# The second expert table's 32 row tiles, gathered and multiplied in reverse order

## The chip, the cores and the metric

The kernel runs as one launch on all 8 cores of a Trainium2 chip. Each core computes 32 of the 256 tokens and reads all weights for itself; the cores don't talk to each other. The metric is the device time of the launch in microseconds, which is that of the slowest core. Cores 0 to 3 are one die, 4 to 7 the other.

## What is computed

One layer of an encoder: a token-mixing part (pooling, attention, gates, an output projection, a layer norm), and then the part that the change touches, PEER retrieval. For each token and each of 8 heads it picks 16 of 16384 experts, takes their rows of two tables, and weighs the second by what the first gives:

```python
ids = jnp.take_along_axis(cidx, pos, axis=-1)      # 16 experts a head, best first
gates = jax.nn.softmax(vals, axis=-1)
ug = jnp.take(u_tab, ib, axis=0)
vg = jnp.take(v_tab, ib, axis=0)
h = jnp.einsum('td,tkd->tk', xb, ug)
a = (jax.nn.gelu(h.astype(jnp.float32), approximate=False) * gb).astype(xb.dtype)
return jnp.einsum('tk,tkd->td', a, vg)
```

The last sum runs over all 128 picks of a token, in any order. The layer ends with `x = LN(alpha*x + f + e)`, with `f` this sum and `e` a gated per-layer embedding.

## The kernel before

**One stream of tiles.** Everything large that a core reads passes through RING, 15 slots (SLOTS) of 128 partitions by 2048 floats, 1 MB each. `stream()` (L63) lists the units in their order: 131 dense weight tiles, then 32 tiles of the first expert table, `("u", j)`, then 32 of the second, `("vexp", j)`. Unit n goes to slot n % 15. GpSimd issues all these transfers in the order of the list. Ahead of unit n `wait_slot` (L434) waits until unit n - 15 has been used: by TensorE (`unit_done`, against the number in USED) and, for a tile of the first table, also by VectorE (`dots_done`).

**The rows of a tile.** A core's picks are 128 partitions (4 heads by 32 tokens) by 32 columns, the slots j: slots 0 to 15 are ranks 0 to 15 of one head of a partition, slots 16 to 31 ranks 0 to 15 of another. Tile j of a table is gathered by one indirect DMA (L499 first table, L509 second), a row of 8192 bytes into each partition, with column j of the row numbers. Where an expert already occurs in an earlier slot, or in a lower partition of the same one, the row number in VIDS (`second_table_rows`) has 16384 added; it is then out of bounds and the gather skips it (`oob_is_err=False`). The weight of such a pick is routed to the row that was first fetched, by the matrices WHICH and SEL. UIDS does likewise for part of the first table.

**The first table.** VectorE takes the dot product of each tile of it with the token's x (L1308, 2.3 us a tile, with smaller dots of TensorE's products between them at L1298). When all 32 dots are done, TensorE turns them, ScalarE applies gelu, VectorE writes the weights into WHICH (L1338), TensorE makes SEL from it (L860), and ScalarE and VectorE copy SEL to SBUF (L886, L1342).

**The second table.** Only then does TensorE start on the tiles `("vexp", j)` (L866): `quad` (L526) waits for the tile's landing and multiplies it with SEL[:, j, :], in 4 column parts (8 matmuls in the records), all added up in one PSUM bank, EXPERT_BANK. The gathers of the second table are already issued before that, as far as the slots are free. After the last tile comes `ln_stats` (L754, L756) with the last layer norm (L1155 to L1170) and the store of the result. USED numbers the units in the order in which TensorE uses them; the layer norm waits for the number of the last one.

Of the kernel before, what the change touches and what calls it, by code (L numbers as in the profile page):

```python
# [59 lines left out]
TILES = 2 * TOPK  # L60


def stream():  # L63

    gates = [("gate", m) for m in range(2 * KD)]
    order = [("poolq", k) for k in range(KD)]

    for m in range(8):
        order += [("k", m), gates.pop(0), gates.pop(0), ("bpool", m - 1) if m else ("grp", 0)]
    order += [("bpool", 7)] + gates[:-4] + [("v", m) for m in range(8)] + gates[-4:]  # L70
    for name, n in (("battn", 8), ("wout", KD), ("wq", KD), ("plew", 2), ("pleg", KD)):
        order += [(name, m) for m in range(n)]
    order += [(name, j) for name in ("u", "vexp") for j in range(TILES)]
    return order


STREAM = stream()
AT = {unit: n for n, unit in enumerate(STREAM)}

# [9 lines left out]
USED = {}  # L89
# [80 lines left out]
def hybrid_block_kernel(nc, a, out):  # L170
    with ExitStack() as ctx:
        def sem(name):
            return ctx.enter_context(nc.semaphore(name))
# [80 lines left out]
        def part(tensor, pattern, word, *shape):  # L254

            words = tensor.rearrange(pattern)[:, word:word + int(np.prod(shape))]
            names = "abc"[:len(shape)]
            return words if len(shape) == 1 else words.rearrange(
                f"p ({' '.join(names)}) -> p {' '.join(names)}", **dict(zip(names[1:], shape[1:])))
# [17 lines left out]
        SEL = part(XT[:, :, :], "p k s -> p (k s)", 0, TILES, T)  # L277
# [33 lines left out]
        PLEW_BANK, PLEG_BANK, EXPERT_BANK = 4, 5, 0  # L311
# [23 lines left out]
        unit_done = sem("unit_done")  # L335
# [95 lines left out]
        def slot_of(unit):  # L431
            return AT[unit] % SLOTS

        def wait_slot(eng, n):  # L434

            if n >= SLOTS:
                before = STREAM[n - SLOTS]
                if before[0] == "u":
                    eng.wait_ge(dots_done, before[1] + 1)
                if on_pe(before):  # L440
                    eng.wait_ge(unit_done, USED[before])

        def wait_unit(eng, unit):

            s = slot_of(unit)
            if unit[0] in ("u", "vexp"):
                first = next(n for n in range(DENSE, len(STREAM)) if n % SLOTS == s)
                eng.wait_ge(expert_in[s], 16 * ((AT[unit] - first) // SLOTS + 1))
            else:
                eng.wait_ge(raw_in[s], 16 * (AT[unit] // SLOTS + 1))  # L450


        @block.sync
        def _(sp):
            sp.wait_ge(out_ready, 1)
            sp.dma_start(out, LN_OUT).then_inc(out_done, 16)
            sp.wait_ge(out_done, 16)


        @block.gpsimd  # L460
        def _(pool):
            def source(name, m):
                if name in ("poolq", "k", "v", "gate"):
                    return a[name][m]
                return a[name][m * P:(m + 1) * P, :]

            def load(n):

                wait_slot(pool, n)
                pool.dma_start(RING[:, n % SLOTS, :], source(*STREAM[n])).then_inc(raw_in[n % SLOTS], 16)  # L470

            for tt in range(NT):
                pool.dma_start(X[:, tt, :], a["x"][tt * P:(tt + 1) * P, :]).then_inc(x_in[tt], 16)
            nc.gpsimd.iota(LANE[:, :], [[1, P]], base=0, channel_multiplier=0,
                           allow_small_or_imprecise_dtypes=True)
            nc.gpsimd.iota(SLOT[:, :], [[P, TILES]], base=0, channel_multiplier=1,
                           allow_small_or_imprecise_dtypes=True)
            nc.gpsimd.iota(SAME_T, [[0, NQ], [1, T]], base=0, channel_multiplier=0,
                           allow_small_or_imprecise_dtypes=True)
            nc.gpsimd.iota(ROWN[:, :], [[0, 1]], base=0, channel_multiplier=1).then_inc(lanes_ready, 1)  # L480
            for n in range(SLOTS):
                load(n)

            pool.wait_ge(xt_act, KD // 4)
            pool.wait_ge(xt_dve, KD // 4)
            nc.gpsimd.tensor_copy(XOWN.rearrange("p b (n t) -> p b n t", n=NQ),
                                  XT[:, :, OWN].rearrange("p (n b) t -> p b n t", n=NQ)).then_inc(own_ready, 1)
            for n in range(SLOTS, DENSE):
                load(n)

            for j in range(TILES):
                n = AT["u", j]
                if j == 0:
                    pool.wait_ge(ids_ready, 1)
                if j == LENT_FROM:
                    pool.wait_ge(urows_ready, 1)
                wait_slot(pool, n)
                rows = IDS[:, 0, j:j + 1] if j < LENT_FROM else UIDS[:, j:j + 1]
                pool.indirect_dma_start(  # L499
                    RING[:, n % SLOTS, :], None, a["peer_u"],  # L500
                    bass.IndirectOffsetOnAxis(ap=rows, axis=0),
                    bounds_check=EXPERTS - 1, oob_is_err=False,
                ).then_inc(expert_in[n % SLOTS], 16)

            pool.wait_ge(rows_ready, 1)
            for j in range(TILES):
                n = AT["vexp", j]
                wait_slot(pool, n)
                pool.indirect_dma_start(  # L509
                    RING[:, n % SLOTS, :], None, a["peer_v"],  # L510
                    bass.IndirectOffsetOnAxis(ap=VIDS[:, j:j + 1], axis=0),
                    bounds_check=EXPERTS - 1, oob_is_err=False,
                ).then_inc(expert_in[n % SLOTS], 16)
# [3 lines left out]
        def _(pe):  # L517
# [3 lines left out]
            def quad(unit, stationary, bank, start, stop):  # L521

                wait_unit(pe, unit)
                s = slot_of(unit)
                for n in range(NQ):
                    r = mm(PS[n * T:(n + 1) * T, bank, :], stationary, RING[:, s, n * QW:(n + 1) * QW],  # L526
                           start=start, stop=stop, skip_group_check=True)
                r.then_inc(unit_done, 1)
# [124 lines left out]
            def group(_):  # L653

                unit = ("grp", 0)
                wait_unit(pe, unit)
                w = RING[:, slot_of(unit), :].rearrange("p (g k c) -> p g k c", g=GROUPS, k=2)
                pe.wait_ge(mixed_sb, 1)
                for kk in range(2):
                    for g in range(GROUPS):  # L660
                        r = mm(PS[g * T:(g + 1) * T, POOL_BANK, 0:2 * P],
                               MXT[:, 2 * (g % 2) + kk, (g // 2) * T:(g // 2 + 1) * T], w[:, g, kk, :],
                               start=(kk == 0), stop=(kk == 1), skip_group_check=True)
                r.then_inc(unit_done, 1)
# [85 lines left out]
            def ln_stats(n):  # L750


                pe.wait_ge(stat_ready, 2 * n + 1)
                mm(PS[:, STAT_BANK, 0:1], SAME_T, MV[:, 0, 0:1], start=True, stop=True).then_inc(stat_mm, 1)  # L754
                pe.wait_ge(stat_ready, 2 * n + 2)
                mm(PS[:, STAT_BANK, 1:2], SAME_T, DEV[:, 1:2], start=True, stop=True).then_inc(stat_mm, 1)  # L756
# [106 lines left out]
                    r.then_inc(sel_mm, 1)  # L863
            pe.wait_ge(sel_act, 1)
            pe.wait_ge(sel_dve, 1)
            for j in range(TILES):  # L866
                quad(("vexp", j), SEL[:, j, :], EXPERT_BANK, False, j == TILES - 1)
            ln_stats(1)


# [133 lines left out]
        def _(dve):  # L1004
# [331 lines left out]
            for n in range(2):  # L1336
# [4 lines left out]
            dve.wait_ge(sel_mm, 2)  # L1341
            v.tensor_copy(SEL[:, :, TOPK:T].rearrange("p j t -> p t j"),  # L1342
                          PS[:, SEL_BANKS[1], :].rearrange("p (t j) -> p t j", t=TOPK)).then_inc(sel_dve, 1)
            dve.wait_ge(unit_done, USED["vexp", TILES - 1])
            layer_norm(1, PS[:, EXPERT_BANK, :], LN_OUT, out_ready)


# [57 lines left out]
```

## Time and profile before

| | us |
|---|---|
| median of 3 timed runs (613.84 to 615.9) | 615.86 |
| the profiled execution, its own time | 611.0 |
| its span, slowest core (core 4) | 609.1 |
| spans of the 8 cores | 603.3 to 609.1 |

| engine, core 4 | busy us | share of the span |
|---|---|---|
| TensorE matmul | 432.0 | 71% |
| TensorE weight load | 167.5 | 27% |
| VectorE | 184.0 | 30% |
| GpSimd | 171.8 | 28% |
| ScalarE | 60.5 | 10% |

The profile is of one execution, with all cores recorded. Its page is that of the slowest core. Busy time says little by itself: what matters is which resource is never without work, and who waits for whom at the end. The granted TensorE clock is given as a share of full speed (2.4 GHz); 0.50 is the lower level, 1.2 GHz. The DMA share is the mean busy share of the core's 16 DMA engines, so 0.75 can be four engines idle, or all of them idle a quarter of the time.

### The profile page before, as it was taken

The numbers are of one execution on the slowest core, as the hardware profiler recorded it, in microseconds if no ns is written. First come the engines' busy times: TensorE is split into PE (matmuls) and PEld (weight loads), VectorE is DVE, ScalarE is ACT, GpSimd is POOL, SyncE is SP. The second block draws the span as 40 slices with busy tenths as digits, with TensorE's granted clock in tenths as the row PEclk, the third lists the DMA queues.
The fourth block names the chain that finished last, engine by engine and source line by source line (L and its number), as shares of the span: only waits on it lengthen the run. The fifth ranks groups of instructions, "written<-read, shape, count | busy, mean of one in ns | idle before, by whom it ended". The sixth has DMA issues, their size and how long they took to land.

```text
span 609.1 us, 6019 instructions; the slowest of 8 cores (603.3 to 609.1 us)
## 1 busy us (share of the span) xinstructions
PE 432.0 (71%) x2524; PEld 167.5 (27%) x2524; DVE 184.0 (30%) x358; ACT 60.5 (10%) x128; POOL 171.8 (28%) x206
## 2 busy tenths in 40 slices
PE   0789997988768966666656566786976566497673
PEld 0423664755413341010011002111910001451000
DVE  3500000000021310000002004778999999500002
ACT  0202100000212203000002001541100000010000
POOL 6111112111211121112111111310867787217100
PEclk9998999998967985557557556597577756558667
DMA  7999999999999999999999999999999999999971
GB/s 224 335 349 344 341 315 351 344 345 341 334 335 350 341 347 339 324 347 345 346 338 352 325 344 339 344 340 349 319 344 338 341 341 319 341 341 338 343 267 46
DMA packets 29642, 199.55 MB, mean 328 GB/s; under 512 B 4972, under 2 KB 5244, under 8 KB 5376
## 3 DMA queue, kind: packets, MB, share of 16 engines
q0 software_dynamic: 28368, 198.56, 95.6%
q10 hardware_dynamic: 1104, 0.35, 0.3%
q8 instruction: 20, 0.33, 0.2%
q1 hardware_dynamic: 144, 0.26, 0.1%
q14 instruction: 6, 0.05, 0.1%
HBM read 206.92 MB, written 0.26 MB: 340 GB/s over the span
## 4 chain that ended last, share of the span: by engine, by line
DMA 61%; PE 20%; issue 10%; DVE 6%; POOL 2%; ACT 1%; POOLq 0%; DVEq 0%
DMA ring<-in_peer_v,second_table_rows 11%; DMA ring<-in_gate 8%; DMA ring<-in_battn 7%; DMA ring<-in_pleg 7%; DMA ring<-in_wq 7%; DMA ring<-in_wout 6%; DMA ring<-in_k 6%; DMA ring<-in_poolq 5%; PE ps L526 5%; DMA ring<-in_peer_u,first_table_rows 4%; PE ps L705 3%; PE ps L607 2%; PE ps L580 2%; PE ps L540 1%; PE ps L583 1%
## 5 line engine op out<-in xcount | busy, mean ns | idle before, releaser
L526 PE MATMUL ps<-ring,x_t 128*32 128x512 f32 x480 | 87.6, 847 | 42.8 <-DVE bias L1298 23.1
L1308 DVE SCALAR_TENSOR_TENSOR x_rows<-ring,x_rows 128x2048 f32<-128x2048 f32 x32 | 73.2, 2288 | 1.1 <-DMA ring<-in_peer_u,first_table_rows 0.3
L526 PE MATMUL ps<-ring,probs 128*32 128x512 f32 x256 | 50.4, 882 | 29.6 <-DMA ring<-in_wq 15.7
L607 PE MATMUL ps<-x_t,ring 128*128 128x256 f32 x256 | 60.4, 397 | 9.0 <-DMA ring<-in_k 9.0
L509 POOL DMA_INDIRECT ring<-in_peer_v,second_table_rows x32 | 50.1, 1566 | 33.8 <-PE ps L526 19.0
L607 PEld LDWEIGHTS ps<-x_t,ring 128*128 128x128 f32 x256 | 50.3, 199 | 21.9 <-DMA ring<-in_k 14.5
L499 POOL DMA_INDIRECT ring<-in_peer_u,first_table_rows x24 | 41.5, 1730 | 36.2 <-DVE first_table_rows L1276 23.1
L526 PEld LDWEIGHTS ps<-ring,x_t 128*32 128x32 f32 x480 | 13.6, 130 | 113.7 <-DVE bias L1298 56.4
L526 PE MATMUL ps<-ring,own_t 128*32 128x512 f32 x256 | 38.5, 702 | 7.2 <-DMA ring<-in_gate 7.2
L526 PE MATMUL ps<-ring,k_t 128*32 128x512 f32 x128 | 27.3, 956 | 16.0 <-DMA ring<-in_wout 16.0
L470 POOL DMA_DIRECT2D ring<-in_gate x32 | 16.9, 527 | 61.9 <-PE ps L607 26.9
L1155 DVE BATCH_NORM_STATS2 bn<-ps 128x6 f32<-128x512 f32 x2 | 1.4, 698 | 107.7 <-PE ps L526 107.7
L526 PEld LDWEIGHTS ps<-ring,probs 128*32 128x32 f32 x256 | 6.3, 130 | 69.4 <-DMA ring<-in_wq 34.9
L580 PE MATMUL ps<-ring,x_t 128*32 128x512 f32 x128 | 22.7, 615 | 1.8 <-DMA ring<-in_poolq 1.7
L1084 DVE COPY k_t<-ps 128x512 f32<-128x512 f32 x2 | 1.3, 686 | 71.3 <-PE ps L607 71.3
L526 PE MATMUL ps<-ring,ya_t 128*32 128x512 f32 x64 | 15.5, 1061 | 9.7 <-DMA ring<-in_battn 9.7
L470 POOL DMA_DIRECT2D ring<-in_wout x16 | 8.4, 527 | 45.5 <-PE ps L526 38.1
L470 POOL DMA_DIRECT2D ring<-in_wq x16 | 8.4, 528 | 42.1 <-PE ps L526 42.1
L1298 DVE SCALAR_TENSOR_TENSOR bias<-ps,x 128x512 f32<-128x512 f32 x28 | 19.2, 687 | 0.4
L554 PE MATMUL ps<-identity,x_rows 128*128 128x128 f32 x32 | 5.8, 365 | 18.9 <-DVE x_rows L1038 18.9
L470 POOL DMA_DIRECT2D ring<-in_pleg x16 | 8.4, 527 | 37.8 <-PE ps L526 37.6
L470 POOL DMA_DIRECT2D ring<-in_bpool x8 | 4.2, 527 | 49.5 <-PE ps L607 39.4
(254 smaller groups left out, 444.9 us busy)
## 6 DMA issues: line engine op xcount, KB each, us to landing
ring<-in_gate POOLq DMA_DIRECT2D x32, 1024.0 KB, 41.1
ring<-in_poolq POOLq DMA_DIRECT2D x16, 1024.0 KB, 33.9
ring<-in_wout POOLq DMA_DIRECT2D x16, 1024.0 KB, 44.0
ring<-in_wq POOLq DMA_DIRECT2D x16, 1024.0 KB, 44.6
ring<-in_pleg POOLq DMA_DIRECT2D x16, 1024.0 KB, 44.5
ring<-in_k POOLq DMA_DIRECT2D x8, 1024.0 KB, 39.3
ring<-in_bpool POOLq DMA_DIRECT2D x8, 1024.0 KB, 38.4
ring<-in_v POOLq DMA_DIRECT2D x8, 1024.0 KB, 43.3
```

The source lines that it names most:

```text
L470: pool.dma_start(RING[:, n % SLOTS, :], source(*STREAM[n])).then_inc(raw_in[n % SLOTS], 16)
L499: pool.indirect_dma_start(RING[:, n % SLOTS, :], None, a["peer_u"], bass.IndirectOffsetOnAxis(ap=rows, axis=0), bounds_check=EXPERTS - 1, ...
L509: pool.indirect_dma_start(RING[:, n % SLOTS, :], None, a["peer_v"], bass.IndirectOffsetOnAxis(ap=VIDS[:, j:j + 1], axis=0), bounds_check=E ...
L526: r = mm(PS[n * T:(n + 1) * T, bank, :], stationary, RING[:, s, n * QW:(n + 1) * QW], start=start, stop=stop, skip_group_check=True)
L540: r = mm(PS[hm * T:(hm + 1) * T, BIAS_BANK, hh * S:(hh + 1) * S], TT[:, NQ * hh + hm, LEAD - NQ * g:LEAD - NQ * g + T], OHC[:, :, LEAD - N ...
L554: r = turn(PS[:, g % 4, (k % 2) * S + tt * P:(k % 2) * S + (tt + 1) * P], X[:, tt, k * P:(k + 1) * P], IDENT)
L580: mm(PS[strip * T:(strip + 1) * T, POOL_BANK, :], XT[:, k, tokens], w[:, n * QW:(n + 1) * QW], start=first, stop=last, skip_group_check=True)
L583: r = mm(PS[n * T:(n + 1) * T, Q_BANK, :], XT[:, k, OWN], w[:, (2 + n) * QW:(3 + n) * QW], start=first, stop=last, skip_group_check=True)
L607: r = mm(PS[:, K_BANKS + h // 2, (h % 2) * S:(h % 2 + 1) * S], RING[:, slot_of(unit), c:c + VD], XT[:, k, :], start=(k == 0 and h % 2 == 0 ...
L705: r = mm(PS[:, PX_BANKS + n % 2, :], PTA[:, hh, kt, :], X[:, kt, c * QW:(c + 1) * QW], start=(kt == 0), stop=(kt == NT - 1))
L1298: v.scalar_tensor_tensor(out=BIAS[:, :, :].rearrange("p h k -> p (h k)"), in0=PS[:, LENT_BANKS[k % 2], :], scalar=1.0, in1=X1[:, :], op0=A ...
L1308: v.scalar_tensor_tensor(out=PRODUCT, in0=RING[:, slot_of(unit), :], scalar=1.0, in1=XREP, op0=ALU.mult, op1=ALU.mult, accum_out=H[:, j:j ...
```

## The change

The order of the second table's tiles is turned round in three places: in the list (and with it in the slot numbers and in USED), in GpSimd's gathers, and in TensorE's products. The marker of the last product in the sum moves from j = 31 to j = 0, and the layer norm waits for the tile of slot 0.

```diff
-    order += [(name, j) for name in ("u", "vexp") for j in range(TILES)]
+    order += [("u", j) for j in range(TILES)] + [("vexp", j) for j in reversed(range(TILES))]
...
             pool.wait_ge(rows_ready, 1)
-            for j in range(TILES):
+            for j in reversed(range(TILES)):
                 n = AT["vexp", j]
...
-            for j in range(TILES):
-                quad(("vexp", j), SEL[:, j, :], EXPERT_BANK, False, j == TILES - 1)
+            for j in reversed(range(TILES)):
+                quad(("vexp", j), SEL[:, j, :], EXPERT_BANK, False, j == 0)
...
-            dve.wait_ge(unit_done, USED["vexp", TILES - 1])
+            dve.wait_ge(unit_done, USED["vexp", 0])
```

VIDS, SEL and the first table are as they were: which rows are skipped still goes by the slot order, from 0 up.

## Rows read from the trace of the kernel before

**Rows 1.** Spans and mean granted clocks of three cores.
```profile
core 4: 609.1 us, clock 0.740
...
core 6: 603.5 us, clock 0.760
core 7: 607.1 us, clock 0.755
```

**Rows 2.** The page, core 4: DMA in 40 slices, then the gathers' queue.
```profile
DMA  7999999999999999999999999999999999999971
GB/s 224 335 349 344 341 315 351 344 345 341 334 335 350 341 347 339 324 347 345 346 338 352 325 344 339 344 340 349 319 344 338 341 341 319 341 341 338 343 267 46
...
q0 software_dynamic: 28368, 198.56, 95.6%
```

**Rows 3.** Core 4, the chain that ended last: start us, us, what.
```profile
522.28 32.37 DMA ring<-in_peer_v,second_table_rows
...
554.69 1.11 PE ps L526 x8
...
565.08 34.60 DMA ring<-in_peer_v,second_table_rows
...
599.72 1.71 PE ps L526 x8
...
601.45 0.71 DVE bn L1155
...
605.84 0.75 DVE probs_t L1170
```

**Rows 4.** Core 4, timeline of GpSimd's gathers: start, us, [idle before, releaser].
```profile
525.05 0.99 POOL L509 DMA_INDIRECT ring<-in_peer_v,second_table_rows  x1 [0.30 <-issue]
543.86 1.00 POOL L509 DMA_INDIRECT ring<-in_peer_v,second_table_rows  x1 [17.81 <-PE ps L526]
...
545.56 1.00 POOL L509 DMA_INDIRECT ring<-in_peer_v,second_table_rows  x1 [0.71 <-issue]
```

**Rows 5.** Core 4 by windows: us, engines' busy, PE clock, DMA share, GB/s.
```profile
540.00:545.00 5.00, 3.89 (x20) 1.14 (x24) 1.01 (x1) 0.00 (x0) 1.00 (x1) 0.50 0.94 331
545.00:550.00 5.00, 5.00 (x48) 1.54 (x44) 0.00 (x0) 0.00 (x0) 3.52 (x4) 0.96 0.96 344
...
585.00:590.00 5.00, 1.97 (x12) 0.24 (x15) 0.00 (x0) 0.00 (x0) 0.00 (x0) 0.64 0.74 256
590.00:595.00 5.00, 4.45 (x28) 0.72 (x32) 0.00 (x0) 0.00 (x0) 0.00 (x0) 0.68 0.41 170
595.00:600.00 5.00, 2.33 (x20) 0.39 (x24) 0.00 (x0) 0.00 (x0) 0.00 (x0) 1.00 0.14 54
```

**Rows 6.** Core 7 by windows, columns as in rows 5.
```profile
545.00:550.00 5.00, 3.85 (x19) 2.63 (x23) 1.01 (x1) 0.00 (x0) 0.00 (x0) 0.50 0.75 279
550.00:555.00 5.00, 5.00 (x44) 1.53 (x40) 0.00 (x0) 0.00 (x0) 2.98 (x3) 0.84 0.48 152
...
553.00:554.00 1.00, 1.00 (x16) 0.38 (x12) 0.00 (x0) 0.00 (x0) 0.74 (x1) 1.00 0.74 131
...
590.00:595.00 5.00, 3.81 (x24) 0.61 (x24) 0.00 (x0) 0.00 (x0) 0.00 (x0) 0.74 0.84 346
595.00:600.00 5.00, 2.91 (x24) 0.31 (x16) 0.07 (x1) 0.00 (x0) 0.00 (x0) 1.00 0.17 70
```

**Rows 7.** Core 6, one window, columns as in rows 5.
```profile
550.00:555.00 5.00, 5.00 (x52) 1.53 (x48) 0.00 (x0) 0.00 (x0) 3.78 (x5) 1.00 1.01 423
```

**Rows 8.** Core 7, timeline: the gather behind the wait, and the last tile.
```profile
551.21 1.00 POOL L509 DMA_INDIRECT ring<-in_peer_v,second_table_rows  x1 [17.85 <-PE ps L526]
...
598.80 1.06 PE L526 MATMUL ps<-ring,x_t 128*32 128x512 f32 x8 [0.79 <-DMA ring<-in_peer_v,second_table_rows]
```

**Rows 9.** Core 4, timeline of TensorE: a tile of the tail.
```profile
586.69 1.93 PE L526 MATMUL ps<-ring,x_t 128*32 128x512 f32 x8 [1.69 <-DMA ring<-in_peer_v,second_table_rows]
```

## The prediction

> **What bounds the kernel now.** I read the core list first, then the busy shares and queues of the page, the chain that ended last, and last the windows around the place that the change touches. The profiled execution has a slowest core of 609.1 us (core 4) against 603.5 us for core 6 [rows 1]; its own time is 611.0 us, so 1.9 us lie around the span. The 3 timed runs have a median of 615.86 us, 4.9 us more. I work out a difference on the profiled execution and add it to the median. The DMA engines are 90% busy or more in every slice but the first and the last two, and they move about 341 GB/s [rows 2]: the kernel is a stream of 195 ring tiles, and nearly everything else fits beside it. What can change the end is DMA work, or time in which a DMA engine has none.
>
> Two stretches of core 4 matter. First the **bubble**: the multiplying tiles need SEL, which needs every dot of the first table. GpSimd issues the 15th gather of the second table at 525.05 us; then the ring of 15 slots is full, and the 16th goes out at 543.86 us, after 17.81 us of waiting for TensorE's first tile [rows 4]. During this the DMA engines live on the 15 queued tiles. The chain shows that the queue was long enough for the engine that matters: one of those tiles is issued at 522.28 us and has wholly landed at 554.65 us, after 32.37 us [rows 3]. The DMA share is 0.94 and 0.96 in the two windows from 540 to 550 us [rows 5], so the average engine lost 0.3 + 0.2 = 0.5 us. Second the **tail**: the last gather is issued at 565.08 us and has landed 34.60 us later; then one tile on TensorE (1.71 us) and the layer norm from 601.45 to 606.59 us [rows 3]. In this tail the share falls to 0.74, 0.41 and 0.14 [rows 5]: the average engine stands idle for 1.3 + 2.95 + 4.3 = 8.6 us before the slowest has landed its part. A tile counts as landed when all 16 engines have reported, so **the end is that of the slowest engine**, which had work throughout.
>
> **The change, part by part.**
> 1. Tile sizes. VIDS puts a row whose expert already occurred in an earlier slot or partition out of bounds, and the gather skips it. The tiles are therefore unequal. The page bears out the sum: queue q0 moved 198.56 MB [rows 2]; 133 plain transfers of 1.0486 MB (131 ring tiles and 2 of x) are 139.5 MB, and the other 59.1 MB are 7214 rows of 8192 bytes, where 64 full tiles would be 8192. How they are spread I counted from the reference's own inputs (its picks, in the kernel's slot order): on core 4 the tiles of the second table have 127, 127, 121 ... rows at the front and ... 98, 100, 95 at the end, 3508 in all, and the other cores are alike. Note that slot 16 is rank 0 of the second group of heads, so the order is by slot, from the fullest to the emptiest. **Total rows and bytes stay the same**; SLOTS, the waits and the number of instructions stay the same, and each index array is still read with its own j. Instructions added or removed: none, 0 us.
> 2. What the queue holds in the bubble. Before, the first 15 tiles of core 4 are slots 0 to 14, 1751 rows; after, they are slots 31 to 17, 1540 rows. The 211 rows less are 211 x 8192 bytes = 1.73 MB, at 341 GB/s **5.1 us less work in the queue**. On the eight cores the difference is 171 to 276 rows, 4.1 to 6.6 us.
> 3. Who loses that. GpSimd still can't issue earlier: the 16th gather waits for TensorE's first tile, which waits for SEL, and SEL depends only on the first table. So 543.86 us stays. An engine which ran dry by then idles 5.1 us more; one whose queue reached beyond the restart loses nothing. The restart itself I bound from core 7, where the bubble came later: issue at 551.21 us [rows 8], and the share, 0.48 over 550 to 555 us, is 0.74 in 553 to 554 us [rows 6], so work arrives 2 to 3 us behind the issue, on core 4 at about 546.5 us. The slowest engine had the queued tiles until past 554.65 us; less 5.1 us that is 549.5 us, still 3 us behind the restart. **The slowest engine never runs dry: cost 0 on the path.** If that cover were gone (restart 3 us later, or the queue 3 us shorter) each further microsecond would be one at the end.
> 4. The average engine idles up to 5.1 us more in the bubble. It has 8.6 us of idle in the tail to pay it with [rows 5]: still 3.5 us early. But engines between the average and the slowest have less slack, and some may end just behind the present last one. I bound this from below by 0 and from above by core 7, which has the least cover: it already lost 1.25 + 2.6 = 3.9 us per engine from 545 to 555 us, and its tail slack is 0.8 us in 590 to 595 and 4.15 us in 595 to 600 us, less the 1.2 us behind its last tile at 598.80 us, so 3.75 us [rows 6, 8]. Its 171 rows less are 4.1 us, of which the average engine feels nearly all: 4.1 - 3.75 = 0.35 us over if the tail became perfectly even, and all 4.1 us if it kept its shape. Core 7 then stands at 607.5 to 611.2 us against 609.1 us of core 4 now: it adds between nothing and 2.1 us to the slowest core. Taken: +0.6 us, nearer to the lower end because the slowest engine of each core keeps its work.
> 5. Restart rate. GpSimd issues a gather every 1.3 us or so once it is freed (545.56 to 565.08 us for 16 more) [rows 3, 4], where 128 rows take 3.1 us at 341 GB/s. So fuller tiles behind the bubble are no trouble for it, and the queue refills at once: 0 us.
> 6. TensorE. Its instructions are the same, 8 matmuls a tile. In the tail, at half clock, a tile takes 1.93 us and then waits 1.69 us for the DMA [rows 9]. Fuller tiles come farther apart, the emptier ones of the catch-up come sooner; only the one after the last landing is on the path, and it is the same work: 0 us, with 0.6 us either way for the clock it happens to get (1.71 us here, 1.06 us on core 7) [rows 3, 8].
>
> Sum: +0.6 us, 611.6 us for the profiled execution and **616.5 us** for the median.
>
> Core 6 moves 423 GB/s from 550 to 555 us while core 7 starves, where a core has about 341 in the stream [rows 2, 7]. That fits the Trainium skill, "HBM Reference", Bandwidth: two cores of a pair share some 716 GB/s, and a core streaming alone measures above its half. By that rule what a dry engine leaves unused is partly taken up by the partner and by the engines that still have rows, so that the added idle time costs less than its length; the sum above would be nearer 0 by it than by counting engine time alone.
>
> **The rivals.**
> *A, the restart decides (slower).* If, in the core that ends last, even the slowest engine is dry before the first new tile arrives, the end is that point plus the rows left, and there are 171 to 276 more of them. The price is 4.1 to 6.6 us, about +5: 621 us. It decides from the point at which the slowest engine's queue ends less than 5.1 us behind the restart (part loss) or before it (whole). For it: core 7 is already close, with a mean share of 0.48 in one window, and the timed runs are 4.9 us longer than the profiled one, for a reason the trace doesn't show; a later bubble in their slowest core would do it. Against it: cores 4 and 7 both still have a spread of engines in the tail.
> *B, the idle time is moved to where it helps (faster).* Engines that idle in the bubble leave their bandwidth to the slow ones, as on cores 6 and 7 (423 against 341 GB/s, 1.24 times [rows 2, 7]). If the slowest engine ran up to 1.24 times as fast for the 5.1 us, it would gain 1.0 us; with the same on the partner 2 us. But the tail idle shrinks by as much as the bubble idle grows, and there the same bandwidth was already left to it [rows 5]. Time: 613.9 to 614.9 us at best.
> *C, no difference at all.* If the skipped rows cost as much as copied ones, the tiles are equal and the order is immaterial: 615.9 us. The 59.1 MB speak against it.
>
> **How the numbers follow.** About 0.5% (3.1 us) is what a measurement of this kernel can tell from no change. Forecast (0 to +2.1 us): 0.62. A: 0.22, of which 0.19 beyond 0.5% and the rest a part loss. B: 0.08, of which 0.05 beyond 0.5% (with what the runs scatter). C: 0.08. So faster 0.05, same 0.76, slower 0.19. The range goes from B's lower end to most of A: 613.8 to 620.5 us.
>
> **What would show it.** In the changed profile: the 16th gather at 543 to 545 us on core 4 as now; the DMA share from 540 to 550 us down from 0.95 to some 0.6 to 0.7; the window from 585 to 600 us fuller than 0.74, 0.41, 0.14, by about the same engine time; q0 still at 198.56 MB; the last landing within 1 us of 599.7 us on a core with a wide spread. The prediction is wrong if the slowest core has a window near 0 after its 15 tiles, or if the 16th gather moves, or if q0's bytes change.

## The result, and the profile after

| | before | changed |
|---|---|---|
| median, 22 runs each | 613.30 us | 615.26 us |
| lowest to highest | 611.64 to 615.90 | 613.49 to 619.29 |
| ratio (95% interval) | | 1.0034 (1.0022 to 1.0046) |
| profiled execution, its own time | 611.0 us | 616.8 us |
| mean of the 8 cores' spans in it | 606.2 us | 611.0 us |

The change costs 2.1 us (0.34% of 613.3), within 0.5%, and clear of zero. The forecast was "within 0.5%", +0.6 us. The profiled pair lies 5.8 us apart; that is more than the change, since single executions scatter by some microseconds: on the mean core the first gather of the second table, before which the two kernels do the same work, already comes 2.1 us later in the changed one (483.3 and 485.4 us). What the pair shows of the mechanism is not in the totals but in the two windows that the prediction names. First the page of the changed kernel, core 5 (the lines that answer to [rows 2]), then its core list (as [rows 1]):

```profile
DMA  8999999999999999999999999999999999949992
GB/s 237 317 340 341 345 331 342 339 337 341 349 341 334 337 334 341 344 336 333 341 341 341 343 336 337 336 341 342 338 337 341 336 339 317 344 165 320 323 352 85
...
q0 software_dynamic: 28368, 198.42, 95.3%
```

```profile
core 4: 610.5 us, clock 0.741
core 5: 614.9 us, clock 0.731
core 6: 611.9 us, clock 0.737
core 7: 609.7 us, clock 0.734
```

The bytes of queue q0 are the same within 0.1%. One slice in the 40 has fallen to 4 tenths and 165 GB/s, and the tail is fuller: 352 GB/s in the slice before the last, which was 267. Core 4 by windows, as [rows 5] (PE clock, DMA share and GB/s are the last three columns):

```profile
540.00:545.00 5.00, 3.85 (x20) 2.87 (x24) 1.01 (x1) 0.00 (x0) 0.00 (x0) 0.50 0.69 283
545.00:550.00 5.00, 5.00 (x44) 1.52 (x40) 0.00 (x0) 0.00 (x0) 2.85 (x3) 0.84 0.68 249
...
585.00:590.00 5.00, 2.99 (x16) 0.20 (x8) 0.00 (x0) 0.00 (x0) 0.00 (x0) 0.50 0.97 333
590.00:595.00 5.00, 3.87 (x16) 0.40 (x16) 0.00 (x0) 0.00 (x0) 0.00 (x0) 0.50 0.97 351
595.00:600.00 5.00, 3.48 (x16) 0.40 (x16) 0.00 (x0) 0.00 (x0) 0.00 (x0) 0.50 0.42 172
```

The share was 0.94 and 0.96 in the bubble and is 0.69 and 0.68; it was 0.74, 0.41 and 0.14 in the tail and is 0.97, 0.97 and 0.42. The average engine now idles in the bubble and works in the tail. Core 5, the slowest, shows the same, harder (the last line is a window of 1 us inside the third):

```profile
540.00:545.00 5.00, 5.00 (x25) 5.00 (x25) 0.00 (x0) 1.36 (x2) 0.00 (x0) 0.50 0.77 283
545.00:550.00 5.00, 3.85 (x20) 1.60 (x24) 1.01 (x1) 0.00 (x0) 0.27 (x1) 0.50 0.18 75
550.00:555.00 5.00, 5.00 (x48) 1.48 (x44) 0.00 (x0) 0.00 (x0) 3.71 (x4) 0.98 0.45 111
...
595.00:600.00 5.00, 2.01 (x12) 0.20 (x8) 0.00 (x0) 0.00 (x0) 0.00 (x0) 0.50 0.98 362
...
551.00:552.00 1.00, 1.00 (x12) 0.27 (x8) 0.00 (x0) 0.00 (x0) 0.69 (x1) 1.00 0.00 0
```

A share of 0.18 over 5 us is about 3 of 16 engines at work, and from 551 to 552 us, just before the new rows come, it is 0.00: all 16 are dry, the slowest among them. That is the sign by which the prediction would know itself wrong ("the slowest core has a window near 0 after its 15 tiles"). On the other seven cores the share in the emptiest microsecond is 0.14 to 0.49, so some engines, 2 to 8 of the 16, still had rows. On core 4:

```profile
547.00:548.00 1.00, 1.00 (x15) 0.27 (x8) 0.00 (x0) 0.00 (x0) 0.60 (x2) 1.00 0.41 172
```

Does the end hang on the restart? That can be read from each core's timeline: the start of the 16th gather (the wait that ends on TensorE, as in [rows 4]) and the start of the last layer norm. For cores 5 and 4 of the changed kernel:

```profile
549.73 0.99 POOL L509 DMA_INDIRECT ring<-in_peer_v,second_table_rows  x1 [17.85 <-PE ps L526]
...
607.30 0.70 DVE L1155 BATCH_NORM_STATS2 bn<-ps 128x6 f32<-128x512 f32 x1 [60.42 <-PE ps L526]
```

```profile
546.44 1.00 POOL L509 DMA_INDIRECT ring<-in_peer_v,second_table_rows  x1 [17.81 <-PE ps L526]
...
602.85 0.70 DVE L1155 BATCH_NORM_STATS2 bn<-ps 128x6 f32<-128x512 f32 x1 [59.25 <-PE ps L526]
```

57.6 and 56.4 us lie between. On core 7 of the kernel before, with its gather at 551.21 us [rows 8], it is 48.7 us:

```profile
599.93 0.70 DVE L1155 BATCH_NORM_STATS2 bn<-ps 128x6 f32<-128x512 f32 x1 [51.57 <-PE ps L526]
```

All eight cores, from the same two lines of each (us):

| profiled execution | 16th gather, cores 0 to 7 | layer norm behind it, cores 0 to 7 |
|---|---|---|
| before | 541.3, 545.1, 542.6, 542.9, 543.9, 544.5, 544.9, 551.2 | 54.8, 53.0, 57.2, 55.1, 57.6, 56.3, 51.4, 48.7 |
| changed | 545.0, 546.9, 546.9, 547.2, 546.4, 549.7, 547.4, 546.3 | 56.8, 55.9, 56.2, 56.0, 56.4, 57.6, 56.6, 55.8 |

In the changed kernel the distance is nearly the same on every core, 55.8 to 57.6 us: the end follows the restart. Before, it spreads from 48.7 to 57.6 us, and the core with the latest restart has the shortest distance: there the end was given by something that doesn't follow the restart. The total work of the slowest engine is the likely cause; the trace doesn't tell the 16 engines apart, so this isn't shown.

### The profile page after: what moved, and what is told of

It is laid out like the page before. It is cut to its first block, busy times and chain, and to the rows that moved or that the text cites. A ratio compares the mean times of both kernels' runs of the same rounds, so it can differ in the third digit from the quotient of the medians.

```text
span 614.9 us, 6019 instructions; the slowest of 8 cores (609.4 to 614.9 us)
## 1 busy us (share of the span) xinstructions
PE 436.5 (71%) x2524; PEld 167.6 (27%) x2524; DVE 183.8 (30%) x358; ACT 60.5 (10%) x128; POOL 174.1 (28%) x206
## 3 DMA queue, kind: packets, MB, share of 16 engines
q0 software_dynamic: 28368, 198.42, 95.3%
## 4 chain that ended last, share of the span: by engine, by line
DMA 52%; PE 25%; issue 11%; DVE 9%; POOL 2%; ACT 1%; POOLq 0%; DVEq 0%
PE ps L526 8%; DMA ring<-in_gate 7%; DMA ring<-in_battn 7%; DMA ring<-in_pleg 7%; DMA ring<-in_wout 7%; DMA ring<-in_wq 6%; DMA ring<-in_bpool 6%; DMA ring<-in_peer_v,second_table_rows 6%; DMA ring<-in_poolq 6%; DVE x_rows L1308 4%; PE ps L705 3%; PE ps L607 2%; PE ps L860 2%; PE ps L580 2%; PE ps L540 1%
## 5 line engine op out<-in xcount | busy, mean ns | idle before, releaser
L526 PE MATMUL ps<-ring,x_t 128*32 128x512 f32 x480 | 91.4, 881 | 40.0 <-DVE bias L1298 21.9
L499 POOL DMA_INDIRECT ring<-in_peer_u,first_table_rows x24 | 43.0, 1793 | 35.0 <-DVE first_table_rows L1276 23.9
L526 PEld LDWEIGHTS ps<-ring,x_t 128*32 128x32 f32 x480 | 13.9, 131 | 114.4 <-DVE bias L1298 57.8
L580 PE MATMUL ps<-ring,x_t 128*32 128x512 f32 x128 | 21.3, 612 | 4.0 <-DMA ring<-in_poolq 3.9
```

The lines of the kernel that those rows point to most:

```text
L499: pool.indirect_dma_start(RING[:, n % SLOTS, :], None, a["peer_u"], bass.IndirectOffsetOnAxis(ap=rows, axis=0), bounds_check=EXPERTS - 1, ...
L580: mm(PS[strip * T:(strip + 1) * T, POOL_BANK, :], XT[:, k, tokens], w[:, n * QW:(n + 1) * QW], start=first, stop=last, skip_group_check=True)
```

## The experiments

In what follows "idle in the bubble" is the sum of (1 - DMA share) x 5 us over the windows from 525 to 565 us, averaged over the 8 cores of a profiled execution, and "idle in the tail" the same from 580 to 600 us: the time in which the average engine stood still. The tail figure also holds what lies between a core's last landing and 600 us (2.7 us on average before the change, where the last tile lands at 597.3 us on average over the cores; landings as the semaphores of the tiles show them), so it falls when the end moves out.

| kernel | ratio to before (95% interval) | idle in the bubble | idle in the tail |
|---|---|---|---|
| before | 1 | 0.9 us | 8.7 us |
| changed | 1.0034 (1.0022 to 1.0046) | 4.8 | 2.3 |
| e1, emptiest 15 first | 1.0031 (1.0014 to 1.0049) | 3.9 | 4.9 |
| e2, only the tail reversed | 1.0000 (0.9981 to 1.0019) | 0.8 | 8.8 |
| e5, delay, forward | 1.0018 (1.0005 to 1.0032) | 2.6 | 6.5 |
| e6, delay, reversed | 1.0126 (1.0106 to 1.0146) | 8.7 | 1.2 |
| e7, dummy products, reversed | 1.0033 (1.0015 to 1.0051) | 4.7 | 4.5 |
| e8, dummy products, forward | 0.9997 (0.9981 to 1.0014) | 0.6 | 9.0 |
| e9, short bubble, reversed | 1.0024 (1.0013 to 1.0036) | 1.1 | 8.0 |
| e10, short bubble, forward | 1.0017 (0.9999 to 1.0035) | 0.3 | 9.2 |

**e1 and e2: which part of the order.** Both replace the order of the second table in its three places by a list:

```diff
+VORDER = list(range(17, TILES)) + list(range(17))                    # e1
+VORDER = list(range(15)) + list(reversed(range(15, TILES)))          # e2
-    order += [(name, j) for name in ("u", "vexp") for j in range(TILES)]
+    order += [("u", j) for j in range(TILES)] + [("vexp", j) for j in VORDER]
...
-            for j in range(TILES):
+            for j in VORDER:
```

Expected of e1:

> Order of the second table's tiles: slots 17 to 31, then 0 to 16. Only the set of the first 15 tiles is that of the change; the fullest tiles are in the second half, but the last tile is slot 16, not slot 0. Theory Q (what counts is how many rows the queue holds when the ring is full): the first 15 tiles are the emptiest, 4 to 6.6 us less work, so the time is that of the changed kernel, 1.5 to 3 us over the kernel before (ratio 1.0025 to 1.005). Rival T (the reversed tail, with its full tiles at the very end, costs the time): slot 16 and its neighbours are middling tiles, so at most a third of the change's loss, ratio below 1.0015.

Expected of e2:

> Slots 0 to 14 in order, then 31 down to 15: the first 15 tiles as before, only the rest reversed. Theory Q: no difference from the kernel before (ratio 0.999 to 1.001), and a DMA share of 0.93 or more in the windows around the 16th gather. Rival T: slower, ratio 1.002 or more.

Measured: e1 1.0031, e2 1.0000. The set of the first 15 tiles carries the whole loss; with it in place the order of the other 17 makes no difference that was found. Core 4 of e1 by windows, its 16th gather and its layer norm:

```profile
545.00:550.00 5.00, 4.84 (x24) 1.35 (x28) 0.05 (x1) 0.00 (x0) 1.38 (x2) 0.50 0.15 62
```

```profile
547.90 0.99 POOL L510 DMA_INDIRECT ring<-in_peer_v,second_table_rows  x1 [17.81 <-PE ps L527]
...
605.01 0.70 DVE L1156 BATCH_NORM_STATS2 bn<-ps 128x6 f32<-128x512 f32 x1 [59.96 <-PE ps L527]
```

The distance is 57.1 us here, and 55.6 to 57.1 us on the 8 cores: the signature of the change. In e2 it spreads from 50.4 to 57.5 us, as before the change, and the windows of its core 2 around the 16th gather (issued at 544.23 us) are full:

```profile
540.00:545.00 5.00, 3.85 (x22) 1.23 (x25) 1.01 (x1) 0.00 (x0) 0.77 (x1) 0.56 1.01 346
545.00:550.00 5.00, 5.00 (x52) 1.61 (x48) 0.00 (x0) 0.00 (x0) 3.64 (x5) 1.00 1.01 349
```

Not every window of e2 kept the 0.93 that was expected (core 6 has 0.75 in one).

**e3, e4, e11, e12: equal tiles.** If the order acts through the tiles' sizes, it must not matter once they are equal. Nothing of the result is left out; duplicates are fetched and get weight 0:

```diff
-            v.tensor_copy(VIDS[:, :], ROWF).then_inc(rows_ready, 1)
+            v.tensor_copy(VIDS[:, :], IDF[:, :]).then_inc(rows_ready, 1)
```

Expected of e3 (forward) and e4 (reversed):

> No row of the second table is skipped (the row numbers carry no out-of-bounds mark; a pick that is a duplicate is fetched and has weight 0), order as before. Left out is nothing of the result. Both theories: 541 to 641 rows more on a core, 13 to 15.4 us more of DMA work at 341 GB/s, of which the 15 queued tiles take 4 us; the time rises by 10 to 15 us. Theory Q adds: no engine runs dry at the 16th gather.

> The same without skipped rows, order reversed as in the change. If the change acts through the tiles' unequal sizes (theory Q), order is immaterial here: within 1 us of e3. If something else of the reversed order costs the time (slots, places of the indices, products in another order), it is slower than e3 by the same 2 us as the change.

Measured: e3 623.19 us, 1.0203 (1.0176 to 1.0231); e4 624.75 us, 1.0234 (1.0207 to 1.0261), beside a median of 610.88 us before. The 12.3 us of e3 fit the rows that are no longer skipped. No core's queue runs dry at the 16th gather in either (idle in the bubble 0.5 us in e3, 0.4 us in e4), as expected. But e4 came out 1.6 us above e3, which overlapping intervals neither confirm nor exclude as a cost of the order itself. So both were run again on another chip:

> e3 once more, beside e12 on the same chip: no row of the second table skipped, order as before. Both theories: 12 to 13 us over the kernel before.

> e4 once more. Theory Q: within 1 us of e11, since all tiles hold 128 rows. If the reversed order costs something besides the tiles' sizes, again 1.5 to 2 us over e11, as in the first pair.

Measured: e11 623.96 us, 1.0233 (1.0219 to 1.0247); e12 623.85 us, 1.0227 (1.0213 to 1.0241). With equal tiles the reversed order costs nothing that was found, and the idle time in the bubble is the same (0.4 us in e11, 0.3 us in e12); the 1.6 us of the first pair did not come again.

**e5 and e6: a later restart with the same tiles.** Between the wait and the issue of the 16th gather GpSimd does 8 index fills into a dead buffer:

```diff
                 wait_slot(pool, n)
+                if n == DENSE + TILES + SLOTS:
+                    for step in range(8):
+                        nc.gpsimd.iota(PAD, [[1, 512]], base=0, channel_multiplier=0,
+                                       allow_small_or_imprecise_dtypes=True).then_inc(pad_done, 1)
+                        pool.wait_ge(pad_done, step + 1)
```

> Order as before; between the wait of the 16th gather and its issue GpSimd does 8 index fills of 512 columns into a dead buffer, some 5.3 us (estimate from the 0.28 us of a 128-column one and the 0.19 us of a 32-column one). That makes the bubble longer by what the change makes the queue shorter, with the same tiles. Theory Q: the cover is used up just as in the change, so it loses about the same, 1.5 to 4 us (ratio 1.0025 to 1.0065), and the layer norm starts 50 to 52 us behind the wait's end plus the delay on every late core. Rival S (the slowest DMA engine always has work, so the end is its own): 0 to 1 us, ratio below 1.0015.

> The same delay in the changed kernel. Theory Q: its cover is gone on every core already (layer norm 55.6 to 57.6 us behind the 16th gather), so the whole 5.3 us come on top of the change: 6.5 to 8.5 us over the kernel before, ratio 1.0105 to 1.014. Rival S (my forecast's own step: the slowest engine still has queued work after the change, 3 us of it): 2 to 5 us over the kernel before.

The delay measured 5.7 us. Core 7 of e6, timeline of GpSimd and start of the layer norm:

```profile
545.24 4.94 POOL L513 IOTA own_t<- 128x512 f32 x8 [17.12 <-PE ps L533]
550.97 1.01 POOL L516 DMA_INDIRECT ring<-in_peer_v,second_table_rows  x1 [0.79 <-PE ps L533]
...
607.29 0.70 DVE L1162 BATCH_NORM_STATS2 bn<-ps 128x6 f32<-128x512 f32 x1 [64.18 <-PE ps L533]
```

e6 stands at 1.0126: 7.7 us over the kernel before (0.0126 x 611.0), 5.6 us over what the change itself costs. A delay of 5.7 us on the reversed order is paid in full within the noise (the interval of e6 is 6.5 to 8.9 us over the kernel before), as on a path without cover, and the layer norm is 60.7 to 62.2 us behind the wait's end on all cores, on average 61.4 us against 56.4 us in the change: 5.0 of the 5.7 us reach it. Theory Q holds and rival S (2 to 5 us over the kernel before) falls: **the step of the forecast by which work left to the slowest engine keeps the cost at 0 doesn't hold.**

The same delay on the forward order cost 1.1 us (0.0018 x 611), of 5.7 us: most of it fell into the cover. That is below the 1.5 to 4 us that theory Q named, though the intervals of e5 and of the change overlap. Its profile has a distance of 53.6 to 57.8 us behind the wait's end, still mixed, on average 55.9 us against 54.3 us before: 1.6 of the 5.7 us reach the layer norm. Its idle time in the bubble is 2.6 us, about half of the change's 4.8. Part of this is scatter in where the bubble ends: the mean over the cores is 543.1 us in e5's profile, 547.0 us in that of the change, 544.5 us in that of before. Over the profiles with a bubble of full length it is no later in the reversed order (547.0, 543.6, 543.2, 544.9, 543.8 us for the change, e4, e6, e7, e12; 544.5, 544.4, 545.1, 543.1, 543.6, 546.9 us for before, e2, e3, e5, e8, e11), so the reversal isn't seen to move it, but it moves by as much from one execution to the next as the change takes from the queue.

**e7 and e8: an attempt to end the bubble sooner.** Dummy products in TensorE's idle gap, to have the clock up when SEL is made:

```diff
+            for _ in range(4):
+                mm(PS[:, PLEG_BANK, :], ONES[:, :], SPREADS[0][:, 0:4, :].rearrange("p c q -> p (c q)"),
+                   start=True, stop=True)
             pe.wait_ge(dots_done, TILES)
             turn_strips(H[:, :], TURN_H).then_inc(hidden_turned, 1)
+            for _ in range(1):
...
```

> In the changed kernel, 4 dummy products of 512 columns on TensorE in its idle gap ahead of the last dots and 1 behind the turn, into a dead bank, so that the clock may be up when SEL is made (its 64 products take 14 us at clock 0.50). If the clock comes up, the 16th gather goes out up to 6 us earlier; theory Q: every microsecond of that shows at the end until the cover is back, so the change's loss goes, ratio to the kernel before 0.998 to 1.001. If the clock stays at 0.50, nothing moves: ratio as the change, 1.003.

> The same dummy products in the kernel before. Theory Q: there the queue covers most cores' bubble, and an earlier 16th gather gives nothing on a core whose slowest engine never ran dry: ratio 0.996 to 1.001. A rival on which the bubble's length sets the end in both orders: as many microseconds gained as the 16th gather comes earlier, ratio 0.993 or less if it is 5 us.

The lever didn't work. Core 4 of e8 by windows:

```profile
520.00:525.00 5.00, 2.39 (x13) 0.64 (x11) 4.11 (x7) 0.23 (x1) 2.54 (x2) 1.00 0.97 336
525.00:530.00 5.00, 4.20 (x20) 4.06 (x20) 1.46 (x3) 0.00 (x0) 0.95 (x1) 0.54 1.00 341
530.00:535.00 5.00, 5.00 (x25) 5.00 (x25) 0.00 (x0) 1.97 (x2) 0.00 (x0) 0.50 1.00 351
```

The granted clock was at its upper level from 520 to 525 us, during and behind the dummies, and was back at 0.50 from 526 us on, through the products of SEL, of which each half still took some 7 us. Nothing moved, so e7 (1.0033) and e8 (0.9997) are a repetition of the change and of before, and agree with them in time.

Their distances agree less sharply: 53.5 to 56.9 us in e7, where the core with the latest restart (549.7 us) has 54.3 us, and 52.7 to 58.9 us in e8. So an even distance is a matter of degree, and a line fitted through the eight cores of a profile tells more: for each microsecond by which a core's restart is later, its layer norm starts 1.2, 1.1, 1.0 and 0.7 us later in the change, e1, e6 and e7, and 0.2, 0.2 and 0.4 us later in before, e2 and e8.

**e9 and e10: a shorter bubble, by leaving work out.** 14 of the 32 products that make SEL are left out, so tokens 17 to 30 of each core get wrong weights:

```diff
                 if t % TOPK == 0:
                     pe.wait_ge(which_ready, t // TOPK + 1)
+                elif TOPK < t < T - 1:
+                    continue
```

> The changed kernel with 14 of the 32 products left out that make SEL (tokens 17 to 30 of a core get no correct weights); that work is in the bubble, about 14 x 0.44 = 6.1 us of TensorE at clock 0.50, so the 16th gather goes out 6 us earlier. Nothing else changes. Theory Q: the cover is back and the change's loss of 2 us is gone, ratio to the kernel before 0.997 to 1.001. Rival T (the loss lies in the tail's fuller tiles): still 1.002 to 1.004.

> The same part left out in the kernel before, for the base of e9. Theory Q: the queue covered the bubble on most cores already, so 6 us less of it bring 0 to 1.5 us, ratio 0.9975 to 1.0. Rival: the bubble's length sets the end in this order too, ratio 0.990 to 0.992.

Core 4 of e9, the 16th gather with its wait, 6.0 us shorter than the change's 17.8 us, and its layer norm:

```profile
540.88 0.99 POOL L509 DMA_INDIRECT ring<-in_peer_v,second_table_rows  x1 [11.83 <-PE ps L526]
```

```profile
602.54 0.70 DVE L1157 BATCH_NORM_STATS2 bn<-ps 128x6 f32<-128x512 f32 x1 [64.51 <-PE ps L526]
```

The traces follow theory Q: idle in the bubble falls from 4.8 to 1.1 us, the tail idle is back at 8.0 us, and the layer norm is 58.1 to 65.3 us behind the gather, uneven again: the restart no longer sets the end. The time follows only in part. e9 has a ratio of 1.0024, outside the 0.997 to 1.001 expected, and e10 has 1.0017 (0.9999 to 1.0035), above the 0.9975 to 1.0 expected. Against e10, its like with the forward order, e9 is slower by 0.9 us in the medians (611.49 to 610.58 us) and by 0.4 us in the ratios, where the change is slower than before by 2.0 and 2.1 us. So the shorter bubble takes away half of the loss or more; the intervals leave room for all of it. In e10 the restart comes 5.0 us earlier than before (539.5 and 544.5 us on the mean core) and nothing is gained: the rival by which the bubble's length sets the end in the forward order too (0.990 to 0.992) falls. Why leaving work out should cost the forward order up to 1 us I can't say; it wasn't followed up.

## Why the prediction was right, and which step failed

The forecast was 0 to +2.1 us with +0.6 us taken; +2.1 us was measured, at the upper end. The class and the range held; one term was mis-sized, and the reason given for it was wrong. Of the signs that the prediction named, most came: the share on core 4 from 540 to 550 us (0.69 and 0.68), the fuller tail, the bytes of q0. Two did not: the 16th gather of core 4 went out at 546.44 us, not at 543 to 545 us (but that core's stream was late before the reversed order could act on it, as the mean core's was), and the slowest core did have a window at 0. By the steps of the prediction:

1. **Tile sizes.** Right: 198.42 MB against 198.56 MB, and with equal tiles (e11, e12) the order is immaterial. The counts are borne out too: on core 4 of e6, whose queue was all but dry, 1990 packets of 8192 bytes start behind the restart, where the prediction's counts leave 3508 - 1540 = 1968 rows.
2. **What the queue holds.** Right in size: idle in the bubble rose by 3.9 us per engine (0.9 to 4.8) against a shortening of 4.1 to 6.6 us, which also fell on engines with some cover left.
3. **Who loses that.** This step failed, in what it concludes. It held that the slowest engine still has 3 us of work when the 16th gather's rows arrive, and that the cost on the path is therefore 0. The first half came true where it was read: on core 4 of the changed kernel the 15 queued tiles have wholly landed at 551.6 us, some 3 us behind the window from 548 to 549 us in which new rows arrive (the share goes from 0.41 to 1.02). Only core 5 was wholly dry. The second half did not: the end follows the restart on core 4 as on core 5 (distances of 56.4 and 57.6 us), and a further delay of 5.7 us costs 5.6 us (e6). So one engine that keeps its work doesn't protect the end: engines that had run dry seem to end as late as it does. Which of the 16 ends last the trace doesn't tell, so that part of the cause stays open. Core 4 was also the core with the most cover: before the change it had the longest distance (57.6 us) and the most idle time of its average engine ahead of the last landing (8.4 us, where core 7 had 3.8). The others had less: core 6 had a distance of 51.4 us and core 7 of 48.7 us. Rival A's condition, that even the slowest engine is dry, was met on core 5, the core that ended last.
4. **What the average engine pays in the tail.** Right in kind, mis-sized in the sum. Counted up to the last landing, the average engine of a core had 6.0 us of idle in the tail before (8.7 less 2.7), not the 8.6 us that core 4 showed, and 3.3 us after. So it paid 2.7 of the 3.9 us with slack, and 1.2 us came out at the end. By the distances it is more: 54.3 us before and 56.4 us after on the mean core, 2.1 us. The two accounts don't meet to the microsecond, and single executions don't allow that. (The profiled pair's 4.8 us on the mean core are these 2.1 us, 2.4 us of a later restart, nearly all of which is there at the first gather of the second table already, and 0.3 us.) Slack, and another path that set the end before, are why the loss is 2.1 us and not 5. An estimate from e5 and e6: with the restart delayed, the mean core's layer norm starts 50.1 us behind the issue of the 16th gather in the forward order and 55.7 us in the reversed one, so the path through the restart is some 5.5 us longer in the latter. Before the change the distance was 54.3 us, so that path had some 4 us of cover, and 5.5 less 4 is 1.5 us. **The term mis-sized is this one, +0.6 us for +2.1 us measured.** That the upper bound from core 7 is 2.1 us as well is luck: it has core 7 end last, at 611.2 us, while in the changed profile core 7 stands at 609.7 us and core 5 ends last at 614.9 us.
5. **Restart rate.** Right: 1.27 to 1.3 us a gather on cores 4 and 5, and the share back at 0.90 to 1.0 in the window from 550 to 555 us on seven cores (core 5, which restarts last, in the next one).
6. **TensorE.** Right: no part of the loss; e2 has the reversed tail at a ratio of 1.0000.

Of the rivals, A was right that the restart decides and had the price (+5 us) too high: it counted the whole shortening, as if the restart had set the end before as well. Its condition, every engine dry, was stricter than what was needed. B, a gain from bandwidth left to slow engines, didn't show. C is excluded by e3, where the skipped rows cost 12.3 us once they are copied.

The rule of the Trainium skill, "HBM Reference", Specifications (TRN2), on the two cores of a pair was weighed for a sum nearer to 0, and the sum came out farther from it. In the changed kernel both cores of a pair are in their bubble at about the same time (core 6 at a share of 0.43 and 149 GB/s from 545 to 550 us, beside core 7 at a share of 0.58 and 205 GB/s), so there was mostly no partner to take what was left. Where there was one, little was taken: from 550 to 555 us core 4 moved 362 GB/s while core 5 moved 111. Core 6, then core 7, of the changed kernel by windows:

```profile
545.00:550.00 5.00, 5.00 (x28) 1.27 (x24) 0.00 (x0) 0.00 (x0) 1.85 (x2) 0.53 0.43 149
```

```profile
545.00:550.00 5.00, 5.00 (x36) 1.45 (x32) 0.00 (x0) 0.00 (x0) 2.57 (x3) 0.68 0.58 205
```

## What to carry to other kernels

Where a ring of buffers has to carry the DMA engines over a stretch in which nothing is consumed, what counts is the work queued at its start, not the number of tiles: put the fullest tiles first, and don't look for a gain or a loss in the order of those behind the stretch. To see how much cover there is, take the distance from the restart to the end on every core, and from more than one profile: the more even it is, the more the restart sets the end; where it shrinks as the restart gets later, something else does. Read the cover from the core that has the least and not only from the slowest one, which here had the most. And don't take it for safe that one engine still has work: the engines that have run dry count too.

## What the runs showed of the hardware that was not expected

- During and behind the dummy products the granted clock was at 1.00 (520 to 525 us of core 4 in e8). TensorE was nearly idle from 521 to 524 us, and the clock was at 0.71 from 525 to 526 us and at 0.50 from 526 us on, where the 64 products of 32 columns run. There it stayed, although TensorE was busy throughout (5.00 us in the window from 530 to 535 us).
- After a queue has run low or dry, the DMA share needs 2 to 3 us from the issue to come back: core 7 before the change, issue at 551.21 us and 0.74 from 553 to 554 us [rows 6, 8]; core 5 of the changed kernel, dry, issue at 549.73 us and a share of 0.00 still from 551 to 552 us.
- A skipped row still costs a packet, of 4 bytes and some 9 ns, where a copied one has 8192 bytes and mostly 309 ns or more: queue q0 has 28368 packets in the kernel before with 198.56 MB, and 28368 in e3, which skips no row of the second table, with 203.29 MB.
- The 16 DMA engines of one core drift far apart: in the kernel before, the average engine stands idle for 6.0 us before the last landing. The skipped rows are not what makes this: with equal tiles of the second table it is 5.7 us (e3) and 5.5 us (e11). Whether that drift can be taken away wasn't tried, and no version that beats both kernels came out of these runs (e2 and e8 are level with the kernel before).
